# Rotary halves of queries and keys exchanged by ScalarE, the sample's mask made once, and a load moved ahead of the replicas

### What does this kernel compute?

```python
def apply_rope(x, cos, sin):
    x1, x2 = x[..., :half], x[..., half:]
    return jnp.concatenate([x1 * c - x2 * s, x2 * c + x1 * s], axis=-1)

def dsa_block(q, qi, wi, q_pos, k, v, ki, k_pos, topk):
    ...
    _, idx = lax.top_k(score, topk)
    ...
    att = jnp.einsum('thd,tkhd->thk', q, k_sel).astype(jnp.float32) * ATT_SCALE
    att = jnp.where(valid[:, None, :], att, -jnp.inf)
    p = jax.nn.softmax(att, axis=-1).astype(v.dtype)
    return jnp.einsum('thk,tkhd->thd', p, v_sel)
```

### What was edited?

In the query and key units VectorE now writes the sine product to `ropb` and the cosine product back into the unit's PSUM bank; ScalarE copies the four groups of 32 partitions of `ropb` crosswise into `ropa`, with a sign, and VectorE adds that to the bank. The eight swap products a layer are gone from TensorE for these units. The sample's mask is formed for 32 partitions by VectorE and copied to the other three groups by ScalarE. SyncE posts the loads of the value units ahead of the first set of replicas.

```diff
--- before.py
+++ after.py
@@ -261,6 +261,9 @@
         rope_mm = sem("rope_mm")
         rope_prod = sem("rope_prod")
         rope_done = sem("rope_done")
+        rope_turned = sem("rope_turned")
+        maskS_ready = sem("maskS_ready")
+        maskS_copied = sem("maskS_copied")
         wi_T = sem("wi_T")
         wrow_ready = sem("wrow_ready")
         relS_ready = sem("relS_ready")
@@ -398,11 +401,11 @@
                     with sp.Fori(2, 5) as i:
                         in_step(m, i, (i - 1) * 2 * STRIP)
 
+                    in_step(m, 5, 4 * 2 * STRIP)
                     sp.wait_ge(u_ready, 4 * m + 4)
                     sp.wait_ge(st_ready, m + 1)
                     sp.wait_ge(kcT_done, 4 * m + 4)
                     replicate(0)
-                    in_step(m, 5, 4 * 2 * STRIP)
                     replicate(1)
                     u = mix_unit(m) + U_IN
                     for i in range(2):
@@ -610,8 +613,32 @@
                 gate(2)
                 split_next(Q)
                 gate(3)
-                for k in range(Q + 1, V):
-                    split_next(k)
+                split_next(Q + 1)
+
+                def turn_halves(k):
+                    s = (5 + k) % 3
+                    act.wait_ge(rope_prod, 2 * (13 * m + 5 + k) + 1)
+                    act.wait_ge(rope_done, 13 * m + max(5, 3 + k))
+                    for j in range(4):
+                        last = act.activation(ropa[QUAD * j:QUAD * (j + 1), s, :],
+                                              ropb[QUAD * (j ^ 1):QUAD * ((j ^ 1) + 1), s, :], ACT.Copy,
+                                              scale=1.0 if j % 2 else -1.0)
+                    last.then_inc(rope_turned, 1)
+
+                split_next(Q + 2)
+                turn_halves(0)
+                split_next(Q + 3)
+                turn_halves(1)
+                turn_halves(2)
+                turn_halves(3)
+                split_next(K)
+                turn_halves(4)
+                split_next(K + 1)
+                turn_halves(5)
+                split_next(K + 2)
+                turn_halves(6)
+                split_next(K + 3)
+                turn_halves(7)
 
                 def save_sample_keys(hp):
                     act.wait_ge(rope_done, 13 * m + 9 + hp + 1)
@@ -624,6 +651,10 @@
                 split_next(V)
                 save_sample_keys(2)
                 save_sample_keys(3)
+                act.wait_ge(maskS_ready, m + 1)
+                for j in range(1, 4):
+                    last = act.activation(maskS[QUAD * j:QUAD * (j + 1), :], maskS[0:DEC, :], ACT.Copy)
+                last.then_inc(maskS_copied, 1)
                 def save_conv(ct):
 
                     act.wait_ge(conv_done, 4 * m + ct + 1)
@@ -943,7 +974,7 @@
                     dve.tensor_tensor(ropb[rows, k % 3, :], src, sin[rows, :], ALU.mult).then_inc(rope_prod, 1)
 
                 def rope_total(k, tile, b):
-                    dve.wait_ge(rope_mm, 13 * m + k + 1)
+                    dve.wait_ge(rope_mm, 5 * m + k + 1)
                     dve.tensor_tensor(tile, ropa[:, k % 3, :], bank(b), ALU.add).then_inc(rope_done, 1)
 
                 def index_products(k):
@@ -955,10 +986,17 @@
 
                 def qk_products(k):
                     dve.wait_ge(w_used, u + Q + k + 1)
-                    rope_products(5 + k, bank(PROJ_BANK[(Q + k) // 4] + k % 4), cosR, sinR)
+                    b = PROJ_BANK[(Q + k) // 4] + k % 4
+                    dve.wait_ge(rope_done, 13 * m + 3 + k)
+                    dve.tensor_tensor(ropb[:, (5 + k) % 3, :], bank(b), sinR[:], ALU.mult).then_inc(rope_prod, 1)
+                    dve.tensor_tensor(bank(b), bank(b), cosR[:], ALU.mult).then_inc(rope_prod, 1)
 
                 def qk_total(k):
-                    rope_total(5 + k, proj[:, (Q + k) * T:(Q + k + 1) * T], PROJ_BANK[(Q + k) // 4] + k % 4)
+                    b = PROJ_BANK[(Q + k) // 4] + k % 4
+                    dve.wait_ge(rope_prod, 2 * (13 * m + 6 + k))
+                    dve.wait_ge(rope_turned, 8 * m + k + 1)
+                    dve.tensor_tensor(proj[:, (Q + k) * T:(Q + k + 1) * T], bank(b), ropa[:, (5 + k) % 3, :],
+                                      ALU.add).then_inc(rope_done, 1)
 
                 def glu_gate(k):
                     dve.wait_ge(w_used, u + G + k + 1)
@@ -1003,7 +1041,7 @@
                 index_products(0)
                 index_products(1)
                 rms_x(s)
-                dve.wait_ge(rope_mm, 13 * m + 1)
+                dve.wait_ge(rope_mm, 5 * m + 1)
                 dve.tensor_tensor(kiT[:], bank(5), rinv[:], ALU.mult).then_inc(rope_done, 1)
                 index_total(0)
                 index_products(2)
@@ -1063,13 +1101,13 @@
                         qk_products(r - 9)
                     if r >= 11:
                         qk_total(r - 11)
+                qk_total(6)
                 dve.wait_ge(dve_chain, mine[0])
-                for j in range(4):
-                    last = dve.tensor_scalar(maskS[32 * j:32 * j + 32, :], score[0:DEC, 384:928], TAKEN, NEG,
-                                             ALU.not_equal, ALU.mult)
-                qk_total(6)
+                dve.tensor_scalar(maskS[0:DEC, :], score[0:DEC, 384:928], TAKEN, NEG,
+                                  ALU.not_equal, ALU.mult).then_inc(maskS_ready, 1)
                 qk_total(7)
-                link(last)
+                dve.wait_ge(maskS_ready, m + 1)
+                dve.wait_ge(maskS_copied, m + 1)
 
                 def softmax_max(n):
 
@@ -1496,26 +1534,18 @@
                 for k in range(4):
                     pe.wait_ge(proj_saved, 8 * m + k + 1)
                     in_unit(G + k, k)
-                def qk_partner(k):
-                    partner(5 + k, PROJ_BANK[(Q + k) // 4] + k % 4)
-
                 pe.wait_ge(kTs_ready, 8 * m + 4)
                 in_unit(Q, 4)
                 in_unit(Q + 1, 5)
                 in_unit(Q + 2, 6)
-                qk_partner(0)
                 in_unit(Q + 3, 7)
-                qk_partner(1)
                 for k in range(4):
                     pe.wait_ge(u_ready, 4 * m + k + 1)
                     in_unit(K + k, k)
-                    qk_partner(2 + k)
                 pe.wait_ge(rope_done, 13 * m + 6)
                 in_unit(V, 4)
-                qk_partner(6)
                 pe.wait_ge(rope_done, 13 * m + 7)
                 in_unit(V + 1, 5)
-                qk_partner(7)
                 def conv(ct, half):
 
                     b = 5 + 2 * (ct % 2)
```

### What did one profiled run look like?

How to read it: one execution, slowest core, us unless ns; L and a number is a source line. 1 busy time by engine, 2 the same in 40 slices (tenths; PEclk the granted TensorE clock), 3 DMA queues, 4 the chain that set the end, 5 groups by cost and what they waited for, 6 DMA issues and landing times.

```text
span 1254.5 us, 24574 instructions
## 1 busy us (share of the span) xinstructions
PE 1229.0 (98%) x9557; PEld 1172.0 (93%) x9557; DVE 806.7 (64%) x1462; ACT 597.7 (48%) x988; POOL 145.5 (12%) x77
## 2 busy tenths in 40 slices
PE   5999999999999999999999999999999999999997
PEld 4999999989959999999999999998896799999997
DVE  5676654679766876664486665447995577766543
ACT  3554444444357654444354444435534675444442
POOL 5000000046530000000000000003555000000000
PEclk9999999999999999999999999999999999999998
DMA  6355554445722355445435555454375044545451
GB/s 192 124 179 167 163 175 160 135 159 160 203 87 68 124 185 183 153 162 163 159 104 185 180 167 179 152 169 163 107 207 167 2 154 139 194 149 172 155 168 38
DMA packets 186102, 189.84 MB, mean 151 GB/s; under 512 B 9348, under 2 KB 181644, under 8 KB 186030
## 3 DMA queue, kind: packets, MB, share of 16 engines
q1 hardware_dynamic: 185230, 188.20, 47.2%
q0 software_dynamic: 416, 0.51, 0.2%
q10 hardware_dynamic: 384, 0.13, 0.0%
HBM read 179.21 MB, written 3.93 MB: 146 GB/s over the span
## 4 chain that ended last, share of the span: by engine, by line
PE 87%; DVE 8%; ACT 2%; issue 2%; DMA 1%; DVEq 0%; SPq 0%; ACTq 0%
PE ps L1246 24%; PE ps L1247 23%; PE ps L1248 23%; PE ps L1531 3%; PE ps L1321 2%; PE ps L1322 2%; PE ps L1325 2%; DVE score L991 2%; DVE m L989 2%; ACT whi L443 1%; PE ps L1402 1%; DMA raw<-in_ffn_w_up 1%; PE ps L1297 1%; DVE wlo L789 1%; PE ps L1702 1%
## 5 line engine op out<-in xcount | busy, mean ns | idle before, releaser
L789 DVE TENSOR_TENSOR wlo<-raw,whi 128x1024 fp32r<-128x1024 f32 (+1 forms) x285 | 339.8, 1194 | 295.7 <-ACT whi L443 292.7
L1246 PE MATMUL ps<-hh,wlo 128*128 128x288 f32 x1744 | 521.7, 299 | 0.7 <-DVE wdiag L1028 0.4
L1247 PE MATMUL ps<-hl,whi 128*128 128x288 f32 x1744 | 514.4, 295 | 0.0
L1248 PE MATMUL ps<-hh,whi 128*128 128x288 f32 x1744 | 512.9, 294 | 0.0
L443 ACT ACTIVATE whi<-raw 128x1024 fp32r<-128x1024 f32 (+1 forms) x336 | 346.1, 1035 | 291.1 <-PE ps L1248 239.8
L1246 PEld LDWEIGHTS ps<-hh,wlo 128*128 128x128 f32 x1744 | 326.8, 187 | 4.0 <-POOL wlo L1195 1.2
L1247 PEld LDWEIGHTS ps<-hl,whi 128*128 128x128 f32 x1744 | 327.4, 188 | 1.2
L1248 PEld LDWEIGHTS ps<-hh,whi 128*128 128x128 f32 x1744 | 328.3, 188 | 0.0
L1246 PE MATMUL ps<-ghi,wlo 128*128 128x288 f32 x704 | 208.4, 296 | 0.0
L1247 PE MATMUL ps<-glo,whi 128*128 128x288 f32 x704 | 207.7, 295 | 0.0
L1248 PE MATMUL ps<-ghi,whi 128*128 128x288 f32 x704 | 207.0, 294 | 0.0
(11 more groups left out here) (207 smaller groups left out, 1081.7 us busy)
## 6 DMA issues: line engine op xcount, KB each, us to landing
raw<-in_ffn_w_up SPq DMA_DIRECT2D x88, 1024.0 KB, 5.1
raw<-in_ffn_w_down SPq DMA_DIRECT2D x32, 1024.0 KB, 5.0
raw<-in_w_in SPq DMA_DIRECT2D x24, 1024.0 KB, 5.3
raw<-in_ffn_w_down SPq DMA_DIRECT2D x16, 768.0 KB, 4.2
raw<-in_w_out SPq DMA_DIRECT2D x8, 1024.0 KB, 5.5
rep<-ext SPq DMA_DIRECT2D x64, 86.5 KB, 3.7
kc<-in_cache_k SPq DMA_DIRECT2D x2, 1024.0 KB, 8.5
vc<-in_cache_v SPq DMA_DIRECT2D x2, 1024.0 KB, 10.5
```

Source lines behind the costliest of these rows:

```text
L789: dve.tensor_tensor(wlo[:, split_slot, 0:n, :], raw[:, raw_slot, 0:n, cols], whi[:, split_slot, 0:n, :].bitcast(F32), ALU.subtract).then_i ...
L1246: pe.matmul(out, wlo[:, slot, k, :], hi, start=start, stop=False)
L1247: pe.matmul(out, whi[:, slot, k, :], lo, start=False, stop=False)
L1248: return pe.matmul(out, whi[:, slot, k, :], hi, start=False, stop=stop)
```

### How long did it take before?

| what | value |
|---|---|
| timed runs | 1256.76 us median (1255.79 to 1258.9) |
| the profiled execution's span | 1254.5 us |
| TensorE matmul busy | 1229.0 us (98%) |
| VectorE busy | 806.7 us (64%) |
| ScalarE busy | 597.7 us (48%) |
| GpSimd busy | 145.5 us (12%) |
| chain that ended last | TensorE 87%, VectorE 8%, ScalarE 2% |
| replica issues | 64 DMAs of 86.5 KB |

### Faster or slower?

The edit cost 1.2% of the run time.

The changed kernel takes 1271.31 us (median of four runs, 1269.65 to 1273.74) against 1256.28 us before (four runs, 1255.08 to 1258.9): 1.0121 times the time, 95% interval 1.0106 to 1.0135. It is slower by 15.0 us; 1271 was predicted, with a range of 1264 to 1278.

A forecast was written before the change was run, and what follows sets the result against it. The prediction took TensorE to bound the kernel, with the load queue arriving together; later output weights put the logits 8 us late, less about 1 us given back: 7 us per layer, 14 in all, so 1271 us, range 1264 to 1278.

The forecast's parts named there:

- The step that placed the gate: At the first layer's sample logits, 338.92 us: TensorE and the load queue arrive together, so removing products alone makes TensorE wait.
- the gate that was named: Sample keys copied by ScalarE at 338.45 us, behind the output-weight split at 337.48, were said to hold the logits.
- The sum: Per layer: output weights queued at 339.4 instead of 331.23, logits near 347, 8 us late, taken as 7; 14 in all.
- 1 us was given back: In the load queue: being less crowded, it should return about 1 us of the logits' 8 us delay per layer.
- The way to the other side: Replicas issue much faster, output weights land by 334, removed products count in full: 1249 us; chance of faster 0.05.

### Why was the prediction right?

- **The main cause.** The slowdown is the moved load. With nothing but the order of the loads changed in the kernel before, and none of the ScalarE copies, it took 1274.92 us, 1.0136 times its time; the whole change gave 1271.31 us, 1.0121 times. The value units' second load may be posted only when the last key unit's low part is formed, at 316.1 us; ahead of the replicas it holds them back from 306.7 to 316.6, and the output weights behind them from 331.2 to 338.0. ScalarE, in program order, stood 12.3 us at the split of those weights (their rounding to a high part), and TensorE 10.4 us for the sample keys, which ScalarE copies behind that split and which the sample's logits (its attention scores) need.
- **The step that placed the gate.** The prediction said that TensorE and the output weights, whose split holds back the sample keys, arrived together before the change, so that removing the swap products alone would buy nothing. The outcome was right: with only the half copies left of the change, the time was 0.9988 of before (interval 0.9975 to 1.0001). But most of the waiting was at an earlier gate, which the prediction did not name: TensorE waited 2.76 us in the first layer and 2.48 us in the second for the first value unit, whose load stands behind the first replicas, and its clock was at 0.80 in the 5 us behind the first of these waits. For the sample keys, the gate that was named, it waited 0.75 us in the second layer; in the first the keys were ready 0.5 us before TensorE was. That TensorE ran without a gap before the change was nearly so: it waited 0.40 us at the first swap product.
- **The size.** The sum had the output weights queued at 339.4 and the logits 7 us late in each layer, after 1 us was given back. They were queued at 338.0, since 32 replicas took 21.4 us to issue rather than the 23.1 of the two sets before, and the logits were 6.3 us late, of which 0.4 us had arisen ahead of the stage. The estimate of when the last key unit's low part would end, 315.7, was met (316.1 with these 0.4 us). The sum left out TensorE's clock, and said so. It fell to 0.50 in the wait, and the way from the logits to the first convolution took 7.44 us instead of 5.54; with TensorE kept busy through the wait it took 5.54 again. So 5.9 + 1.9 = 7.8 us in the first layer stood against 7. By the second layer's first convolution it was 16.4 us, and 1.2 us were made good by the end. The late load cost less than the sum had it and the clock more; that 1271 came out to a third of a microsecond is in part luck.
- **What was said of the copies.** The prediction held that the ScalarE copies and the mask finish before the output weights come and decide nothing. In the changed order that is so of the half copies: ScalarE was through with them at 330.8 us, 13 us before it could split the output weights. The mask copies don't finish before: they stand behind the same split and ran from 345.12 to 347.11. They decided little there, since the loss was as large without any copies (1274.92 us). They are not free, though. With the order put back and the mask copies left, the kernel took 1264.23 us, 1.0048 times the time before. The 2 us of mask copies pushed ScalarE's output splits, and GpSimd's low parts after them, onto two VectorE scalings, which took 2.33 and 2.41 us instead of 0.50, and TensorE waited 2.85 us and then ran at the lower clock. With the mask made by VectorE instead, behind the last rotary sum, the time was 1254.3 us.
- **The way to the other side.** The prediction named replicas that issue so much faster that the output weights land by 334 and the time is 1249 us. They did issue without a weight load among them, but the 32 still took 21.4 us, against 12.0 and 11.1 us for the two sets before, and ScalarE could split the output weights only at 343.8.
- **What stayed open.** The half copies take the swap products, 7.7 us by the prediction's count, off TensorE, but no kernel here had both the value and the output loads early enough to show them at the end.

### What carries over to other kernels?

Before a load is moved up in a queue that works in program order, ask what its own wait is, and what stands behind it: a load that can't be posted yet blocks everything after it, here 32 DMAs and the next weights. Follow the delay through the next in-order engine as well, to its end: moving the copies of the sample keys and the mask ahead of ScalarE's split of the late weights let the logits start 10.5 us earlier, and the kernel still took 1272.34 us, because the saved value unit and the exponentials were behind the same split, and VectorE's scalings ran beside GpSimd. And work taken off the busiest engine is worth what the next arrival allows; with the half copies alone that was nothing that could be told from none.

### What did the runs show of the hardware?

A VectorE scaling of a 128x544 tile with one tensor input took 0.50 us alone; beside a GpSimd subtraction it ended only just behind it: 2.33 us, from 347.11 to 349.44, beside one that ran from 346.76 to 349.15. The mask operations of the kernel before show the same: four of them took 7.04 us beside GpSimd, and the last of these, when GpSimd was done, 0.43. VectorE's rotary sums with one input in PSUM took 0.43 to 0.46 us whether GpSimd worked or not. The Trainium skill's page "SBUF — State Buffer", section "SBUF: two separate sides", says that VectorE in its faster modes and GpSimd lock a shared pair of ports for a whole instruction, so that one blocks rather than shares; these traces agree.

That 2 us of copies on ScalarE can move GpSimd's work onto such an instruction, 5 us later on a third engine, I had not expected; with the order of loads put back it left the kernel 6 us slower than before the change, over its two layers.
